# Queries and keys of the dilated attention in seven half-size block products

### Which function is being tuned?

```python
for layer in range(DEPTH):                      # DEPTH = 2, x is [512, 1024]
    h = rms_norm(x, norm_g[layer])
    p = h @ w_in[layer]
    c_q, c_kv, k_r, gate_a, dil_qkv, gate_b = jnp.split(p, split_points, axis=-1)
    a = mla_attention(c_q, c_kv, k_r, ...) * jax.nn.silu(gate_a)
    b = dilated_attention(dil_qkv, cos_d, sin_d) * jax.nn.silu(gate_b)
    x = x + jnp.concatenate([a, b], axis=-1) @ w_out[layer]

def dilated_attention(dil_qkv, cos, sin):       # 3 groups, 8 heads of 64
    qkv = dil_qkv.reshape(B, S, DIL_GROUPS, 3, DIL_HEADS, DIL_HD)
    for g, (window, dil) in enumerate(DIL_PAIRS):
        q = partial_rope(qkv[:, :, g, 0], cos, sin)   # rotates 16 of 64
        k = partial_rope(qkv[:, :, g, 1], cos, sin)
        v = qkv[:, :, g, 2]
        ...banded attention over the tokens at stride dil...

def adaln(cond, mod_w, mod_b):                  # second block, both layers
    return jnp.split(jax.nn.silu(cond) @ mod_w + mod_b, 6, axis=-1)
```

### What was edited?

A query projection and a key projection of one group become one set. Their weights are taken as a 2x2 matrix of blocks (query or key columns; low or high four chunks of features), the tokens as 2x2 (low or high chunks; early or late 256 tokens), and the block product is made with 7 products of 4 chunks and 256 columns instead of 8, with sums of blocks on VectorE ahead of the products and between their results. Eight of the nine sets of pairs 1 to 3 are done so in each layer. The rotation now reads SBUF, since results are added up there. ScalarE copies the first product of each set. The token sums lie where x was, so x is read again later in each layer.

```diff
+SETS = ((1, 1), (1, 2), (2, 0), (2, 1), (2, 2), (3, 0), (3, 1), (3, 2))
+ROTATED = {(0, 0): ((0, 1), (0, 0)), (0, 2): ((1, 1),), (0, 3): ((1, 0),), (1, 0): ((2, 1),), (1, 1): ((3, 1),), (1, 2): ((4, 1),),
+           (1, 3): ((4, 0),), (2, 0): ((5, 1),), (2, 1): ((6, 1),), (2, 2): ((7, 1),), (2, 3): ((7, 0),)}
+BETWEEN = {(1, 1): (2, 0), (1, 2): (3, 0), (2, 1): (5, 0), (2, 2): (6, 0)}
...
+    hsum = by(at(X_AT, 4096), 4, KD // 2)
+    wsum = by(at(W_AT + 2048, 2048), 2, 2, KD // 2)
...
-                if L + 1 == DEPTH:
-                    sp.wait_ge(x_stored, 16 * NT)
-                    for t in range(NT):
-                        sp.dma_start(x[:, t, :], d["x1"][t * P:(t + 1) * P, :]).then_inc(x_in_order, 16)
...
+                sp.wait_ge(pa_ready, base + pa_qk(3, 2, 1) + 1)
+                for t in range(NT):
+                    if L + 1 < DEPTH:
+                        sp.dma_start(x[:, t, :], d["x"][t]).then_inc(x_again, 16)
+                    else:
+                        sp.dma_start(x[:, t, :], d["x1"][t * P:(t + 1) * P, :]).then_inc(x_in_order, 16)
...
+            def project_set(L, s, parts):
...
+                products = ((w[:, low, tile(0)], hT[:, low, early]), (a[:, 1], b[:, 1]), (w[:, high, tile(0)], hT[:, high, early]),
+                            (w[:, low, tile(1)], b[:, 2]), (w[:, high, tile(1)], b[:, 3]), (a[:, 0], b[:, 0]),
+                            (w[:, high, tile(0)], hT[:, high, late]))
+                for i in parts:
+                    n = PA * L + part_of(s, i)
...
+                    bank_free(n)
+                    weights, moving = products[i]
+                    for k in range(KD // 2):
+                        m = nc.tensor.matmul(psA[:, n % 2, 0:2 * P], weights[:, k, :], moving[:, k, :],
+                                             start=(k == 0), stop=(k == KD // 2 - 1))
+                    m.then_inc(pa_ready, 1)
...
                         elif hp:
-                            project_qk(L, hp + 1, t, 0)
+                            project_set(L, 3 * hp - 1 + t, range(0, 3))
                         else:
-                            project_qk(L, 1, (1, 2, 2)[t], (1, 0, 1)[t])
+                            project_set(L, (0, 1, 1)[t], range(0, 3) if t == 1 else range(3, 7))
                         dil_turn(L, hp, t, 0)
                         if hp < 3 and t < 3:
-                            if hp and not (hp == 2 and t == 2):
-                                project_qk(L, hp + 1, t, 1)
-                            project_v(L, hp + 1, t)
-                        elif hp == 2:
-                            project_v(L, 3, 3)
+                            if hp:
+                                project_set(L, 3 * hp - 1 + t, range(3, 7))
+                            if (hp, t) != (2, 2):
+                                project_v(L, hp + 1, t)
...
+            def weights_summed(L, s, which):
...
+                if which == 0:
+                    dve.wait_ge(w_loaded[loaded], 16 * (LOADS[loaded] * L + count))
+                    nc.vector.tensor_tensor(both, a21, a22, ALU.add)
+                elif which == 1:
+                    nc.vector.tensor_tensor(a21, a11, a21, ALU.subtract)
+                elif which == 2:
+                    nc.vector.tensor_tensor(less, both, a11, ALU.subtract).then_inc(sums_ready, 1)
+                else:
+                    nc.vector.tensor_tensor(a12, a12, less, ALU.subtract).then_inc(sums_ready, 1)
...
+            def set_low(L, s):
+
+                set_out(L, s, 1)
+                if s + 1 < len(SETS):
+                    weights_summed(L, s + 1, 0)
+                set_out(L, s, 2)
+                weights_summed(L, s, 3)
+                if s + 1 < len(SETS):
+                    weights_summed(L, s + 1, 1)
+
+            def set_high(L, s, between=None):
+
+                for i in (3, 4, 5, 6):
+                    set_out(L, s, i)
+                    if i == 3 and s + 1 < len(SETS):
+                        weights_summed(L, s + 1, 2)
+                    if i > 3 and between:
+                        rotation(*between, i - 4)
+                if between:
+                    rotation(*between, 3)
+
+            def rotation(s, c, i):
+
+                out = qk_out(*SETS[s], c)
+                dve.drain()
+                if i == 0:
+                    nc.vector.stream_shuffle(swapped[:], out, SWAP)
+                elif i == 1:
+                    nc.vector.tensor_tensor(out, out, ropeD[:, 0, :], ALU.mult)
+                elif i == 2:
+                    nc.vector.tensor_tensor(swapped[:], swapped[:], ropeD[:, 1, :], ALU.mult)
+                else:
+                    rotated(*SETS[s], c)
...
                         if hp in (1, 2) and t < 3:
-                            rotated(hp + 1, t, 0)
-                            if not (hp == 2 and t == 2):
-                                queries_keys_out(L, hp + 1, t, 1)
-                                rotated(hp + 1, t, 1)
...
+                            set_high(L, 3 * hp - 1 + t, BETWEEN.get((hp, t)))
+                        for s, c in ROTATED.get((hp, t), ()):
+                            set_rotated(s, c)
```

More of the change, by code:

```diff
@@ L41 @@
 PAIRS_1 = HEADS // 2
-PA, PA_CKV, PA_V0, PA_VM, PA_KM, PA_QM, PA_GB, PA_OUT = 88, 4, 8, 16, 20, 21, 76, 80
+PA, PA_CKV, PA_V0, PA_VM, PA_KM, PA_QM, PA_GB, PA_OUT = 128, 4, 8, 16, 20, 21, 116, 120
 PA_MLA = (23, 29, 35, 41)
-PA_QK = {1: ((41, 42), (44, 45), (47, 49)), 2: ((54, 55), (57, 58), (60, 61)), 3: ((66, 67), (69, 70), (72, 74))}
-PA_V = ((8, 10, 12, 14), (46, 48, 50, 51), (56, 59, 62, 63), (68, 71, 73, 75))
-PA_NEAR_V = ((9, 11, 13, 15), (52, 53, 64, 65))
+PA_QK1 = (41, 42)
+SETS = ((1, 1), (1, 2), (2, 0), (2, 1), (2, 2), (3, 0), (3, 1), (3, 2))
+SET_LOW, SET_HIGH = (44, 52, 64, 72, 80, 91, 99, 107), (47, 56, 67, 75, 83, 94, 102, 110)
+PA_V = ((8, 10, 12, 14), (51, 55, 60, 61), (71, 79, 87, 88), (98, 106, 114, 115))
+PA_NEAR_V = ((9, 11, 13, 15), (62, 63, 89, 90))
+SUMS = 1 + 2 * len(SETS)
+ROTATED = {(0, 0): ((0, 1), (0, 0)), (0, 2): ((1, 1),), (0, 3): ((1, 0),), (1, 0): ((2, 1),), (1, 1): ((3, 1),), (1, 2): ((4, 1),),
+           (1, 3): ((4, 0),), (2, 0): ((5, 1),), (2, 1): ((6, 1),), (2, 2): ((7, 1),), (2, 3): ((7, 0),)}
+BETWEEN = {(1, 1): (2, 0), (1, 2): (3, 0), (2, 1): (5, 0), (2, 2): (6, 0)}
 TT, T_C, T_KR, T_MLA, T_DIL = 78, 8, 13, 14, 46
@@ L169, in first_block @@
     qk_roped = sem("qk_roped")
+    sums_ready = sem("sums_ready")
+    x_again = sem("x_again")
     gated = sem("gated")
@@ L201, in pa_qk, with part_of @@
     def pa_qk(hp, g, c):
-        return PA_QK[hp][g][c] if hp else PA_MLA[g] + 4 * c
+        if (hp, g) in SETS:
+            assert c == 1
+            return part_of(SETS.index((hp, g)), 6)
+        return PA_QK1[c] if hp else PA_MLA[g] + 4 * c
+    def part_of(s, i):
+        return SET_LOW[s] + i if i < 3 else SET_HIGH[s] + i - 3
     def pa_v(hp, t):
@@ L337, in _ @@
                     queries_keys(L, hp + 1, 0)
[L338 to L341, removed]
                     sp.wait_ge(pa_ready, base + pa_qk(hp, 1, 1) + 1)
@@ L347, in _ @@
                     load(0, d["w_v"][L, hp + 1], KD * 256)
+                    if hp == 2:
+                        sp.wait_ge(pa_ready, base + PA_NEAR_V[1][3] + 1)
+                        sp.dma_start(ring[2][:, 2048:4096].rearrange("p (j n) -> p j n", j=2),
+                                     d["w_gb"][L, 0:2].rearrange("j p n -> p j n")).then_inc(spare_loaded, 16)
                 if L + 1 == DEPTH:
@@ L487, in project_qk @@
                 columns(PA * L + pa_qk(hp, g, c), lambda k: w[:, k, tile(c)], hT, range(KD))
+            def project_set(L, s, parts):
+                slot, at, loaded, count = QK_SLOT[SETS[s][0]][SETS[s][1]]
+                w = eighths(slot, at, 2 * P)
+                early, late = slice(0, 2 * P), slice(2 * P, S)
+                low, high = slice(0, KD // 2), slice(KD // 2, KD)
+                a, b = wsum[:, s % 2], hsum
+                products = ((w[:, low, tile(0)], hT[:, low, early]), (a[:, 1], b[:, 1]), (w[:, high, tile(0)], hT[:, high, early]),
[4 more added lines that the diff above has]
+                    if i == 0:
+                        pe.wait_ge(w_loaded[loaded], 16 * (LOADS[loaded] * L + count))
+                    elif i == 1:
+                        pe.wait_ge(sums_ready, SUMS * L + 2 * s + 2)
+                    elif i == 6:
+                        pe.wait_ge(sums_ready, SUMS * L + 2 * s + 3)
+                    bank_free(n)
[4 more added lines that the diff above has]
+                    m.then_inc(pa_ready, 1)
             def project_v(L, hp, t):
@@ L707, in _ @@
                             else:
-                                project_qk(L, 1, 1, 0)
+                                project_set(L, 0, range(0, 3))
                             mla_turn(L, m, 0)
@@ L724, in _ @@
                         elif hp == 2 and t == 3:
-                            project_qk(L, 3, 2, 1)
```

(97 more changed lines are left out.)

### What does the profiler show before the change?

The page is one execution under the profiler, slowest core; times in us unless marked ns, Lnnn a source line. Parts: engine busy times, 40 slices in busy tenths (PEclk is TensorE's granted clock), DMA queues, the critical chain, the costliest instruction groups (busy, mean ns, idle before and its releaser), DMA issues.

```text
span 2022.0 us, 28519 instructions
## 1 busy us (share of the span) xinstructions
PE 1977.7 (98%) x10560; PEld 1193.9 (59%) x10560; DVE 750.9 (37%) x1628; ACT 561.8 (28%) x1227; POOL 731.3 (36%) x1057
## 2 busy tenths in 40 slices
PE   9999999999999999999999999999999899989999
PEld 6544556655455455566554556547887444448886
DVE  1344443343112344433464637435222411444223
ACT  3234342215121443422152216422111311122110
POOL 1757576757575667676400121001100100001001
PEclk9999999999999999999999999998999999999999
DMA  7332434243354434332754220108996621139995
GB/s 289 113 123 81 139 127 154 69 180 120 114 196 146 162 106 138 125 132 90 280 227 167 78 83 1 64 32 321 375 365 231 242 83 42 63 132 359 364 367 209
DMA packets 74035, 338.03 MB, mean 167 GB/s; under 512 B 8712, under 2 KB 11206, under 8 KB 59334
## 3 DMA queue, kind: packets, MB, share of 16 engines
q1 hardware_dynamic: 41688, 216.98, 29.0%
q0 software_dynamic: 27920, 103.82, 14.7%
q10 hardware_dynamic: 4320, 15.73, 1.9%
HBM read 292.47 MB, written 44.04 MB: 166 GB/s over the span
## 4 chain that ended last, share of the span: by engine, by line
PE 91%; DVE 4%; DMA 2%; issue 2%; ACT 1%; DVEq 1%; SPq 0%; POOL 0%; ACTq 0%; POOLq 0%
PE psA L464 25%; PE psA L1844 11%; PE psA L1728 9%; PE psA L456 9%; PE psA L1765 6%; PE psA L627 5%; PE psSO L1874 5%; PE psT L443 3%; PE psA L505 3%; PE psSO L534 3%; PE psSO L544 2%; PE psT L1839 1%; DVE pool_mem L2694 1%; PE psSO L565 1%; PE psSO L600 1%
## 5 line engine op out<-in xcount | busy, mean ns | idle before, releaser
L464 PE MATMUL psA<-gB,pool_mem 128*128 128x512 f32 x1024 | 455.3, 597 | 0.0
L464 PEld LDWEIGHTS psA<-gB,pool_mem 128*128 128x128 f32 x1024 | 189.5, 190 | 224.2 <-issue 224.2
L395 POOL TENSOR_TENSOR pool_mem<-pool_mem,cs 128x256 f32<-128x256 f32 x448 | 271.3, 640 | 126.6 <-DMA pool_mem<-in_mod_w 126.0
L399 POOL TENSOR_TENSOR pool_mem<-pool_mem 128x256 f32<-128x256 f32 x336 | 246.2, 762 | 30.2 <-issue 22.3
L1844 PE MATMUL psA<-pool_mem 128*128 128x128 f32 x1952 | 224.2, 275 | 0.0
L1844 PEld LDWEIGHTS psA<-pool_mem 128*128 128x128 f32 x1952 | 221.6, 192 | 1.9 <-issue 1.9
L1728 PE MATMUL psA<-pool_mem 128*128 128x512 f32 (+1 forms) x528 | 208.8, 554 | 5.8 <-DVE pool_mem L2298 2.3
L456 PE MATMUL psA<-pool_mem,gB 128*128 128x256 f32 (+2 forms) x768 | 189.6, 403 | 1.6 <-ACT gB L797 1.6
L456 PEld LDWEIGHTS psA<-pool_mem,gB 128*128 128x128 f32 x768 | 143.9, 190 | 43.5 <-issue 7.1
L1728 PEld LDWEIGHTS psA<-pool_mem 128*128 128x128 f32 x528 | 99.3, 190 | 109.4 <-issue 99.5
L1679 POOL DMA_INDIRECT pool_mem<-xs_scratch,idx x4 | 3.9, 968 | 361.9 <-DVE idx L2432 361.3
(11 more groups left out here) (329 smaller groups left out, 2435.8 us busy)
## 6 DMA issues: line engine op xcount, KB each, us to landing
pool_mem<-in_w_gu SPq DMA_DIRECT2D x32, 2048.0 KB, 9.8
pool_mem<-in_mod_w POOLq DMA_DIRECT2D x56, 1024.0 KB, 7.9
pool_mem<-in_w_dn SPq DMA_DIRECT2D x32, 1024.0 KB, 13.3
pool_mem<-in_w_qk SPq DMA_DIRECT2D x24, 1024.0 KB, 5.1
ys_scratch<-pool_mem ACTq DMA_DIRECT2D x30, 512.0 KB, 9.7
ys_scratch<-pool_mem POOLq DMA_DIRECT2D x1, 12288.0 KB, 44.5
pool_mem<-in_odd_w_in SPq DMA_DIRECT2D x5, 2048.0 KB, 13.9
pool_mem<-in_w_out SPq DMA_DIRECT2D x4, 2048.0 KB, 8.2
```

What stands on the lines that cost most here:

```text
L395: nc.gpsimd.tensor_tensor(wm[:, b, k], wm[:, b, k], c_all[:, k].to_broadcast([P, MCH]), ALU.mult)
L399: nc.gpsimd.tensor_tensor(wm[:, b, k], wm[:, b, k], wm[:, b, n + k], ALU.add)
L464: m = nc.tensor.matmul(psA[:, n % 2, :], w(i), src[:, k, :], start=(i == 0), stop=(i == len(ks) - 1))
```

### What were the times without the change?

| | |
|---|---|
| time, median of 3 (us) | 2025.71 (2023.87 to 2028.7) |
| profiled execution, its own time (us) | 2023.61 |
| its span (us) | 2022.0 |
| PE, TensorE matmul, busy | 1977.7 us, 98% |
| DVE, VectorE, busy | 750.9 us, 37% |
| ACT, ScalarE, busy | 561.8 us, 28% |
| POOL, GpSimd, busy | 731.3 us, 36% |
| chain that ended last | PE 91%, DVE 4%, DMA 2%, issue 2% |

### What did the forecast say?

TensorE, busy for 98% of the span, was taken to bound the kernel where the change acts. The fill landing 18 us later, less 4 us won, was given as about +13 us: 2038 us, range 2026 to 2050.

### Faster or slower?

Run time went up by 1.8%.

The kernel with the change takes 2062.53 us (median of 4, 2060.49 to 2065.46) against 2024.79 us for the kernel before (median of 4): 37.7 us more, ratio 1.0184, 95% interval 1.0164 to 1.0204. It is slower, as forecast, but beyond the range of 2026 to 2050 us. The profiled execution took 2065.46 us.

The account below looks back on a forecast made before the run.

Parts of the forecast that it names:

- The fixed point: Last layer, last pair's first tile: VectorE waits for the 12 MB fill before its first column sum, so the gain ends there.
- How much later GpSimd is: GpSimd's work ahead of the fill: about 110 added VectorE operations at 0.1 to 0.2 us each end it 10 to 20 us later.
- The reload of x: Reading x again, 2 MB, falls beside the fill: a sixth of its bytes, about 5 us.
- The lead of TensorE: Seven products save 32 us over 16 sets, perhaps 25 us after bank waits; VectorE reaches the fill some 25 us earlier.
- a step of some 19 us: In the changed sets VectorE gains sums and 256-column additions but was expected to keep up with steps this long.
- not 2.0: Saving per query and key set on TensorE: 14.1 us before, 12.1 us with seven products.
- less 4 us: At the last pair's wait, with the fill where it was, only 4 us are won (1037.3 - 1033.3).

### Why the direction was right and the size was not

**Main cause.** The change made the kernel slower because VectorE, in order, waits in the last layer for a 12 MB DMA fill that GpSimd starts when its own long side task is done; the change made GpSimd later, and everything TensorE does next hangs on VectorE. In the changed kernel that wait is 42.7 us, and TensorE's behind it 40.6 us. With the wait alone taken out (the sums written to another place, and SyncE's later loads waiting for the fill instead), the changed kernel took 2022.17 us instead of 2062.53 us, against 2025.89 us for the kernel before in the same runs. The same edit in the kernel before changed nothing (ratio 0.9992, interval 0.9980 to 1.0003): there the fill landed 2 us before VectorE came.

**The fixed point was foreseen rightly.** The prediction said that whatever the products win ahead of the last pair ends at that wait, and that the time is then set by when the fill lands.

**How much later GpSimd is: the term that was mis-sized.** The prediction counted about 110 added VectorE operations with both inputs in SBUF and took 0.1 to 0.2 us each, 10 to 20 us. The count was right: 64 sums of weights, 8 sums of tokens that are twice as long, and 32 multiplications of the rotation that read PSUM before. But the fill started 35.6 us later (1021.93 against 986.33), of which 32.9 us are GpSimd's own operations grown longer. That is 0.3 us for each added operation. That VectorE's work does this was shown both ways: 114 unused operations in the kernel before moved the fill by 13.3 us and the time to 2042.38 us, and the changed kernel without its 64 sums of weights started the fill 24.1 us sooner.

The two groups of GpSimd operations from which the prediction took its price (5.54 us beside VectorE's rotation, 4.61 us beside little work, in the kernel before) would have given more. Of the rotation's four operations two have both inputs in SBUF:

```profile
939.96 0.97 DVE L1003 TENSOR_TENSOR pool_mem<-pool_mem,ropeD 128x512 f32<-128x512 f32 x1
941.00 0.95 DVE L1005 TENSOR_TENSOR pool_mem<-pool_mem 128x512 f32<-128x512 f32 x1
```

The difference of 0.93 us is 0.23 us over all four and 0.47 us over these two. VectorE pays as well: the multiplication that reads PSUM took 0.67 us there, and in the changed kernel the rotation's three arithmetic operations took 0.69 us each while GpSimd waited for a store (983.8 to 987.5). The Trainium skill, "GPSIMD Engine Reference", section "1. Specifications", says that GpSimd's SBUF interfaces are shared with VectorE, with contention when a VectorE instruction has two SBUF inputs; the traces agree. The price per operation is not a constant. By the length of GpSimd's own operations it was 0.14 us for the unused multiplications in the kernel before, 0.17 us for as many unused subtractions on blocks of columns in their place (2036.34 us) and 0.28 us for the sums of weights. By the fill's start it reads 0.12, 0.10 (11.7 us over 114) and 0.38 us, but that start also carries GpSimd's idle time: in two versions without the wait for the fill, one with less rotation, GpSimd's operations took 593.9 and 593.8 us and the fill started at 1025.38 and at 1011.20. The form of the operand does not set the price, as the two kinds of spare work show. That it is where the operations fall against GpSimd's own was only argued, and one number speaks against it: the spare operations took 962 and 893 ns in the mean, the sums of weights 864 ns, so by their own length the spare ones met GpSimd no less. What sets the price stays open.

**The reload of x, sized rightly.** The fill took 49.4 us instead of 44.5, for the 5 us forecast. The prediction gave a sixth of the fill's bytes as its reason, which of 44.5 us is 7.4 us; the 5 us come out at the rate of all transfers together, 421 GB/s while TensorE stood still in the changed kernel (1050 to 1070 us). It stayed at 44.4 with added VectorE work and no reload, and at 49.5 with the reload and less VectorE work.

**The lead of TensorE: a step that failed without moving the result.** The prediction put VectorE some 25 us ahead at that wait. It was 4.2 us ahead at the operation that opens the column sums (1025.16 against 1029.40). The prediction's step "I expect it to keep up with a step of some 19 us" failed: in the last step with a set, which has no values projection, VectorE needed 19 to 20 us (1009.23 - 989.11 = 20.1 us in the second layer) where TensorE needed 15.0 us, and at the start of the last pair TensorE waited 4.2 and 4.3 us for the last rotation in the two layers. The granted clock fell to 0.50, the 1.2 GHz level, in each wait and stayed there for 5.4 and 5.1 us of the work behind it. Where VectorE did keep up, a step with a full set took as little as 18.5 us instead of 20.1: 1.6 us less per set, not 2.0. Without most of the last set's rotation the waits were 1.3 us, the clock stayed at 1.00, and the lead at the last pair's second tile was 7.7 us instead of 2.5 us in the first layer and 15.0 us instead of 0.9 us in the second (all without the wait for the fill). Eight sets at 1.6 us would be 12.8 us in the first layer; what took the other 5 us there was not found. None of this made the loss: with a longer lead VectorE would only have waited longer for the same fill.

**The clock behind the long wait: left out.** After 40 us without work TensorE ran at half clock, here in the changed kernel:

```profile
1070.00:1075.00 5.00, 1.27 (x9) 0.97 (x10) 3.30 (x7) 0.82 (x3) 0.00 (x0) 0.50 0.03 14
1075.00:1080.00 5.00, 5.00 (x9) 2.17 (x10) 3.99 (x7) 3.32 (x5) 0.00 (x0) 0.74 0.00 0
```

(the last three columns are granted clock, DMA share and GB/s). The tile after the wait took 12.2 us instead of 9.8 us from its first VectorE read to the next tile's, 2.4 us more; the tile behind that took 9.8 us again. The Trainium skill, "TensorE: Matmul & The Clock Gate", section "What's actually happening", has the idle state at 1.2 GHz; the trace agrees.

**The sum as measured.** 35.6 us (GpSimd later) + 4.9 us (fill longer) - 2.2 us (the fill had landed that long before VectorE came) = 38.3 us at the first column sum, where the traces show 38.4. Right behind it 2.5 us were won, as VectorE found the next tiles' products ready for which it had waited 1.22 and 1.09 us before, and 2.4 us were lost to the clock; the two nearly cancel. Measured on the whole: 37.7 us. The prediction had the landing 18 us later, less 4 us, for about 13 us (its difference is 14 us, and the middle of its own terms, 15 us for GpSimd and 5 us for the reload, would have put the landing 20 us later).

### What carries over to other kernels?

Before counting what a faster engine wins, follow the next wait of every engine to what doesn't get faster with it; here 2 us of slack stood between a free wait and one of 42.7 us. Work put on an idle VectorE is not free when GpSimd computes beside it and something waits for GpSimd: read GpSimd's mean ns per operation, not its idle share. Moving a small buffer off the source of a long DMA took the wait away, and with it 40.4 us (2062.53 to 2022.17 us); it won nothing in the kernel before, where the wait was free.

### What was not expected of the hardware?

TensorE waits of a few microseconds cost twice: behind the waits of 4.2 and 4.3 us TensorE ran for another 5.4 and 5.1 us at a granted clock of 0.50, where 8 score records took 1.22 and 1.23 us instead of 0.71 us. And the delay that one VectorE operation brings to GpSimd's own operations differed by a factor of two between the spare operations (0.14 and 0.17 us) and the sums of weights (0.28 us). These busy times repeat within 1.1 us between kernels that differ only in the wait for the fill (559.9 and 559.3 us; 592.8 and 593.9 us), while the start of the fill moved by 3.4 and 3.5 us between the same pairs.
